# Filler matmuls ahead of the scores and projections of a step, in a hybrid decoder's attention phase

## The diff under test

In each step of the loop, the filler half-chunks that the pace asks for are put into the plan ahead of the scores (S), projections (Z, X), loads (N) and weight splits (W) of that step. What the Zs of the step will count is added to the pace beforehand (`coming`). If the filler so placed leaves a chunk open, the next Z still closes it first. Nothing else is touched.

```diff
             h, G, j = steps[n - LAG]
             if j == 4 * G + 3:
                 plan.append(("O", h, G))
+        coming = sum(2 * (s[0] == "Z") for s in after.get(n, []))
+        while spent + coming + fill.at - first < total * (n + 1) / (len(steps) + 1) and fill.at < len(fill.pieces):
+            fill.half()
         for s in after.pop(n, []):
             if s[0] == "Z":
                 fill.before_z()
                 spent += 2
             plan.append(s)
-        while spent + fill.at - first < total * (n + 1) / (len(steps) + 1) and fill.at < len(fill.pieces):
-            fill.half()
     fill.end()
```

## What the kernel has to compute

```python
z = h @ w_in                      # one input projection; q, k, v, gates g_a and g_b are column blocks of z
q = rms_norm(q, q_norm_g);  k = rms_norm(k, k_norm_g)
c = cumsum(logf, axis=1)
s = einsum('bqhd,bkhd->bhqk', q, k) * HEAD_DIM ** -0.5
s = s + (c[q] - c[k]);  s = where(qpos >= kpos, s, -inf)
p = softmax(s, axis=-1)
attn = einsum('bhqk,bkhd->bqhd', p, v)
...
m = sigmoid(g_a) * (a @ w_pa) + sigmoid(g_b) * (b @ w_pb)
x = x + m @ w_out
```

## The kernel as it stood

| what | value |
|---|---|
| measured time | 2157.71 us |
| profiled execution | 2161.27 us, span 2159.6 us |
| TensorE matmuls busy | 1941.4 us, 90% of the span |
| VectorE busy | 981.4 us, 45% |
| ScalarE busy | 678.0 us, 31% |
| GpSimd busy | 486.1 us, 23% |
| mean granted TensorE clock | 0.965 of full speed |

### One profiled run, no edit

The page is one execution under the profiler, slowest core; times in us unless marked ns, Lnnn a source line. Parts: engine busy times, 40 slices in busy tenths (PEclk is TensorE's granted clock), DMA queues, the critical chain, the costliest instruction groups (busy, mean ns, idle before and its releaser), DMA issues. The chain is left out here.

```text
span 2159.6 us, 31030 instructions
## 1 busy us (share of the span) xinstructions
PE 1941.4 (90%) x11188; PEld 1780.0 (82%) x11188; DVE 981.4 (45%) x2322; ACT 678.0 (31%) x1487; POOL 486.1 (23%) x499
## 2 busy tenths in 40 slices
PE   2789989999896999898979898999997789989899
PEld 2689888999775889897859898989996588889876
DVE  3335646554255324444434365565533633344441
ACT  3233434444232322103223343443433232221020
POOL 0432323331111112202015132333211021121010
PEclk9999999999997999999989999999999899999999
DMA  2341231212213322433222313131212152214341
GB/s 92 71 102 43 57 80 51 78 52 78 77 47 93 112 83 67 156 108 127 103 63 59 103 47 81 48 92 49 70 47 81 39 152 84 72 51 154 107 166 59
DMA packets 215499, 178.38 MB, mean 83 GB/s; under 512 B 50004, under 2 KB 186724, under 8 KB 215348
## 3 DMA queue, kind: packets, MB, share of 16 engines
q1 hardware_dynamic: 215348, 176.41, 28.3%
HBM read 131.65 MB, written 44.71 MB: 82 GB/s over the span
## 5 line engine op out<-in xcount | busy, mean ns | idle before, releaser
L71 PE MATMUL bank<-keep_hhi,at_fhi 128*128 128x384 f32 (+1 forms) x768 | 261.1, 340 | 16.2 <-ACT at_th L754 16.2
L73 PE MATMUL bank<-keep_hhi,at_flo 128*128 128x384 f32 (+1 forms) x768 | 254.6, 331 | 0.0
L72 PE MATMUL bank<-keep_hlo,at_fhi 128*128 128x384 f32 (+1 forms) x768 | 254.5, 331 | 0.0
L71 PE MATMUL bank<-at_whi,keep_hhi 128*128 128x384 f32 (+3 forms) x576 | 201.3, 349 | 17.6 <-POOL at_wlo L838 17.5
L71 PE MATMUL bank<-keep_hhi,br_whi 128*128 128x384 f32 (+1 forms) x576 | 196.2, 341 | 20.6 <-POOL br_wlo L1109 20.6
L72 PE MATMUL bank<-at_wlo,keep_hhi 128*128 128x384 f32 (+3 forms) x576 | 198.0, 344 | 0.0
L73 PE MATMUL bank<-at_whi,keep_hlo 128*128 128x384 f32 (+3 forms) x576 | 197.7, 343 | 0.0
L72 PE MATMUL bank<-keep_hlo,br_whi 128*128 128x384 f32 (+1 forms) x576 | 189.7, 329 | 0.0
L73 PE MATMUL bank<-keep_hhi,br_wlo 128*128 128x384 f32 (+1 forms) x576 | 189.5, 329 | 0.0
L800 ACT ACTIVATE at_prob<-at_prob,at_nmx 128x128 f32<-128x128 f32 (+7 forms) x128 | 99.5, 777 | 280.4 <-DVE at_nmx L982 280.3
L991 DVE TENSOR_TENSOR at_ptlo<-bank,at_pthi 128x512 fp32r<-128x512 f32 x192 | 106.0, 552 | 157.6 <-ACT at_pthi L810 157.6
(11 more groups left out here) (240 smaller groups left out, 4406.2 us busy)
## 6 DMA issues: line engine op xcount, KB each, us to landing
mg_gate<-gates SPq DMA_DIRECT2D x32, 544.0 KB, 7.0
at_stage<-in_w_in SPq DMA_DIRECT2D x128, 128.0 KB, 2.6
at_stage<-in_w_in SPq DMA_DIRECT2D x64, 192.0 KB, 2.7
gates<-at_th SPq DMA_DIRECT2D x64, 192.0 KB, 2.3
br_stage<-in_w_in SPq DMA_DIRECT2D x48, 256.0 KB, 3.2
at_decay<-ncum SPq DMA_DIRECT2D x16, 512.0 KB, 4.1
br_k<-in_cache_k SPq DMA_DIRECT2D x32, 256.0 KB, 3.0
br_v<-in_cache_v SPq DMA_DIRECT2D x32, 256.0 KB, 3.0
```

The source lines that it names most:

```text
L71: nc.tensor.matmul(out, sh, mh, start=start and i == 0, stop=False)
L72: nc.tensor.matmul(out, sh, ml, start=False, stop=False)
L73: last = nc.tensor.matmul(out, sl, mh, start=False, stop=stop and i == n - 1)
```

## Expected

The prediction took TensorE to bound the attention phase. Output-addition waits of +7 us and about -3 us from the filler's bank wait and first-step scores summed to +4 us, 0.2%: 2162 us, range 2147 to 2178.

## Timing with the edit

The kernel needs nearly the same time, 0.48% more.

The changed kernel took 2170.89 us (median of 5 runs, 2166.93 to 2173.62) against 2159.7 us for the kernel before in the same series: ratio 1.0048, 95% interval 1.0027 to 1.0068, about 11 us slower (the two medians alone give 1.0052). The forecast was 2162 us with a range of 2147 to 2178, which holds the measured time. Whether the change lies within half a per cent is not decided: the interval has 0.5% inside it.

A forecast was written before the change was run, and what follows sets the result against it.

The forecast's parts named there:

- The forecast of +4 us, range 2147 to 2178: Whole kernel: +7 us of output-addition waits and about -3 us of other waits, 0.2% slower; within 0.5% had chance 0.60.
- All that can move is TensorE's idle time: Attention loop: arithmetic stays the same, so only TensorE's idle time, 14.0 us a layer, about 28 us in two, can change.
- The thin place is the output addition: The next query group's first product waits for this 0.69 us VectorE addition, 14 times; scores now start about 4 us later.
- The way to a slower time that the prediction named: Late scores hold ScalarE and VectorE most of a half-chunk at 14 output additions: 28 us more, 2186 us; slower, chance 0.25.
- A half-chunk is 4.0 us of TensorE: Filler ahead of the scores: 12 matmuls of about 0.34 us each, so 4.0 us of TensorE per half-chunk.
- Half a microsecond more for each of 14 waits for the output addition, +7 us: First product of each next query group: each of 14 waits for the output addition grows half a microsecond, +7 us.
- VectorE's order, scores and copies ahead of the addition, sets the wait: Output addition on VectorE: it runs in order behind the previous step's scores and copies, and those scores now start later.
- About -3 us from the tanh wait and the first step's scores: Wait for a filler's bank, 2.5 us a layer, may go; first step's score burst meets idle VectorE: about -3 us together.

## Afterwards

### Why the prediction was right in its range and wrong in its terms

**The main cause.** The changed kernel is about 0.5% slower (2170.89 against 2159.7 us) because at two of the 96 steps a layer (72 and 84), the score tile of 1024 columns now starts behind the filler, one step ahead of an output move. ScalarE works in order: it waits for that tile's maximum, runs the exponential (1.15 us), and only then the step's copy (0.47), tanh (0.48) and output copy (0.59), behind which VectorE adds the output (0.68). TensorE has only one half-chunk of about 2.1 us to run meanwhile and waits 2.07 and 2.30 us. With the old order put back at these two steps alone the kernel took 2157.51 us; with the new order at these two alone, in the kernel before, 2178.55 us; with the exponential of the two tiles put behind the output copy on ScalarE (and with it VectorE's scaling), the plan untouched, 2158.51 us.

**The forecast of +4 us, range 2147 to 2178: it held in part by luck.** The measured change is +11 us. The two steps alone cost about 13 us (2170.89 against 2157.51 us), which no term of the sum contained, and the other moved steps gave back some, 0.23%.

**All that can move is TensorE's idle time: nearly right.** TensorE's busy time moved by 1.2 us and the span by 11.5 us. What this step left out is the clock. Behind the wait of 2.30 us the next half-chunk took 3.57 in place of 2.15 us: ten of its twelve matmuls were followed by the next start 0.32 us later in place of 0.17, and the granted clock was 0.83 over 10 us, which is a stretch at the 1.2 GHz level in a window otherwise at 2.4 GHz. This cost 1.4 us a layer, a quarter of the loss; it counts as busy time, so elsewhere the busy time fell by about 1.6 us. The Trainium skill, page "TensorE: Matmul & The Clock Gate", section "What's actually happening", says that how busy the engine has recently been sets whether the array runs at full or half clock; the trace agrees behind this wait, with starts 0.32 us apart against 0.173. Behind the wait of 2.07 us the clock stayed at 1.00.

**The thin place is the output addition: right.** The way to a slower time that the prediction named, late scores that hold ScalarE and VectorE at the output addition, was the one that happened. It was priced at 14 waits that the kernel before already had; it happened at four other additions, two a layer, that TensorE had not waited for before.

**A half-chunk is 4.0 us of TensorE: wrong by a factor of two, the mis-sized term.** It came from 12 matmuls times a mean duration of 0.34 us. Matmuls overlap: in the timeline they start 0.173 us apart, and a half-chunk lasts 2.15 us. As an estimate from these waits, a half-chunk of 4.0 us, 1.85 us longer, would have left 0.2 and 0.45 us of the 2.07 and 2.30 us.

**Half a microsecond more for each of 14 waits for the output addition, +7 us: the mean hid the shape.** TensorE's waits for the addition rose from 14.1 to 20.2 us, +6.1; that this is close to the estimate is luck. It is four new waits of 2.07 to 2.31 us, while the old ones stayed, shrank or went (at step 25 of either layer 2.96 before, 2.07 after). The places follow from the plan: where a projection or two half-chunks come behind the output move no new wait arose.

**VectorE's order, scores and copies ahead of the addition, sets the wait: mostly the wrong engine.** With VectorE's scaling put behind the addition in all such steps the two waits fell only to 1.99 and 1.97 us (2167.02 us). It is ScalarE's exponential, ahead of its output copy, that sets them: with it moved behind that copy they went.

**About -3 us from the tanh wait and the first step's scores: not borne out.** The tanh wait did not go; it rose from 16.2 to 24.5 us. The score wait fell from 13.8 to 7.4 us, but not in the first step of the first layer, where the three waits came to 2.3 us before and after. The two together rose by 1.9 us. Without the two bad steps the change is 0.23% faster (interval 0.12 to 0.33%), and the steps with weight splits, where the new tanh waits lie, changed nothing measurable by themselves (2160.08 against 2160.85 us). Which of the remaining 24 steps gain was not tried.

### What to carry to other kernels

Moving work on the busiest engine also moves when the other engines, each in order, get theirs: ask at each step what stands in their queues ahead of the next thing that the busiest engine will wait for. Size the cover (the work that the busiest engine still has to run before its next wait) by the spacing of starts in the timeline, not by count times mean duration, and look at the few places with the least cover rather than at the mean. When only a few steps lose, undo those steps or reorder the other engine's queue there.

### What the runs showed of the hardware that had not been expected

An idle gap of about 2 us in a stream of matmuls that had run at the full granted clock can be followed by matmuls at half rate; in the changed kernel such a gap cost 1.4 us more than its length. The length of the gap alone does not say whether it is. In the changed kernel the granted clock was 0.83 from 540 to 550 us, behind the gap of 2.30 us, and stayed at 1.00 from 490 to 500 us, behind the gap of 2.07 us at step 73. With the new order at the two steps alone, the gap at step 73 was 2.06 us in the first layer and 2.07 in the second; the clock fell behind the first (0.83 from 490 to 500 us) and not behind the second (1.00 from 1550 to 1560 us). With VectorE's scaling put behind the addition it fell behind gaps of only 1.99 and 1.97 us (0.83 from 490 to 500 and from 540 to 550 us). What else decides it was not tried.
